# Six weight units of a conformer block in native fp32 instead of three cut products, and a new order of low parts, totals and the first Silu

## The chip, the cores and the metric

One Trainium2 chip, all 8 cores, one program; each core computes 128 of the 1024 output rows and reads all weights. The metric is device microseconds of one execution, of its slowest core. Five engines work side by side in a core and meet through semaphores: TensorE (PE in the profile, PEld its weight loads), VectorE (DVE), ScalarE (ACT), GpSimd (POOL) and SyncE (SP), which here issues the loads of weights.

## The reference, cut to what matters

One layer of a streaming encoder, all in fp32: half a SwiGLU FFN, three parallel branches with sigmoid gates, an output projection, half a second FFN, and a final RMSNorm. D is 1024, the FFN's inner width 2816.

```python
x = x + 0.5 * swiglu_ffn(rms_norm(x, ffn1_norm), ffn1_w_up, ffn1_w_down)
h = rms_norm(x, mix_norm)
u_conv, q, k, v, mq, g_logits = split(h @ w_in)
y_conv = silu(layer_norm(depthwise(glu(u_conv)))) @ conv_w_pw
y_att = chunked_attention(q, k, v, rel_bias) @ att_w_o
y_mem = memory_attention(mq, rms_norm(mem, mem_norm) @ mem_w_kv) @ mem_w_o
gates = sigmoid(g_logits + b_gate)
y = gates[0] * y_conv + gates[1] * y_att + gates[2] * y_mem
x = x + y @ w_out
x = x + 0.5 * swiglu_ffn(rms_norm(x, ffn2_norm), ffn2_w_up, ffn2_w_down)
return rms_norm(x, final_norm)
```

## The kernel before, in words

**Cut products.** Most products are not run in native fp32. Each operand is cut in two: a high part, which is the number rounded to `float32r`, and a low part, the rest. `step` (L660) then issues three matmuls: high by high, high by low, low by high. The high part of a weight is written by ACT (`split_hi`, L1129, its copy on L1139), the low part by DVE (`split_lo`, L1544, and `cut_lo`, L482, its subtraction on L485). Activations are cut in the same way: ACT rounds, DVE subtracts (`cut`, L1551, on L1552). Native fp32 stands in three places: the first group of the first FFN (L718, L730), the conv units (L849), and attention itself. A native matmul shows as two records in the trace.

**Units.** Weights come in units of 128x1024 fp32 (512 KB). Behind the first FFN they have running numbers: memory keys 0 to 3 (`U_MK`), memory values 4 to 7, conv 8 to 15, queries, keys and values 16 to 31, gates 32 to 55, mixes 56 to 67 (`U_MIX`), output projection 68 to 75 (`U_OUT`), second FFN 76 to 141 (`U_FFN2`). From the gates on a unit is two steps, so six matmuls of 128x512. A unit that is not cut is named by `is_cut` (L216); before, these are the conv units alone.

**Buffers.** SP (L598 to L615) loads the units in order into 8, later 16 raw slots. A slot is given free by the low part of its unit (L605), or, of a unit that is not cut, by PE's use of it (`w_used`, L608). SP waits in order, so a late slot holds all later loads. High and low parts live in four slots each (`CUT`); ACT may write a high part when PE has used the unit four earlier (`cut_before`, L221).

**Order.** Each engine has one written-out sequence of instructions with waits, and nothing reorders it. On PE, behind the first FFN: memory key unit 0, then `total()` (L697, L822; column sums of x squared, for the norm), key units 1 to 3, value units, conv units. The totals release ACT's `deviation` (L1172) and DVE's `normalise` (L1563), which writes for each half and row `scaled` (L1574), the low part of the row before (L1579) and, after every odd row of the first half, one low part of a value unit (L1581).

Behind the attention: `branch(i)` (L1006) multiplies a branch's output by two units, in the order of `MIX` (L151): conv, memory and attention for columns 0 to 511 (c = 0), then the same for c = 1. DVE's `mix(i)` (L1922) multiplies by the gate and adds to y. `turn_y(c)` (L1043) transposes half of y, ACT rounds it (`round_y`, L1465), DVE writes its low part (`cut_y`, L1936). Then the output units follow in `OUT_ORDER` (L156): (c, j) is column half c and row quarter j. When c = 0 is complete, DVE's `add_out(0)` (L1953) adds to x and multiplies by the norm's gain into `h2`; `turn_res(0)` (L1053) transposes that before the last output unit. `up2(g, js)` (L1077) multiplies the turned h2 by the up units of group g of the second FFN, `turn_hidden(g)` (L1092) and `down2(g)` (L1101) do the rest of the group. ACT's Silu of group g (L1523) waits for the fourth up unit of its group.

```python
for i in range(len(MIX)):                    # DVE, L1944
    if i == 5:
        cut_y(0)
    split_lo(U_MIX + 2 * i + 1 + CUT)
    mix(i)
split_lo(U_OUT + 1 + CUT)
cut_y(1)
```

Of the kernel before, what the change touches and what calls it, by code (L numbers as in the profile page):

```python
# [35 lines left out]
P = 128  # L36
# [113 lines left out]
CONV_BRANCH, ATT_BRANCH, MEM_BRANCH = 0, 1, 2  # L150
MIX = tuple((b, c) for c in range(2) for b in (CONV_BRANCH, MEM_BRANCH, ATT_BRANCH))  # L151
GATE_BANK = (1, 2, 0, 1, 2, 0)
MIX_BANK = (1, 2, 0, 3, 4, 5)
V_BANK = (4, 5, 6, 7, 0)

OUT_ORDER = ((0, 0), (0, 1), (1, 0), (1, 1), (0, 2), (0, 3), (1, 2), (1, 3))  # L156


def up_unit(base, g, s):
    return base + (s if g == 0 else 6 * g - 2 + s)  # L160


# [51 lines left out]


def is_cut(u):  # L216

    return not U_CONV <= u < U_Q


def cut_before(u):  # L221

    return u - CUT - (U_Q - U_CONV) if U_Q <= u < U_Q + CUT else u - CUT

# [16 lines left out]
def program(nc, a, y_out):  # L241
    bias_rows = nc.dram_tensor("bias_rows", (HEADS, P, LOC), F32, kind="Internal").ap()
    with ExitStack() as ctx:
        def sem(name):
            return ctx.enter_context(nc.semaphore(name))
# [113 lines left out]
        into = hid_regions[1]()  # L359
        yt_hi, yt_lo = into("yt_hi", [P, KT, P], F32R), into("yt_lo", [P, KT, P], F32R)  # L360
        into = hid_regions[0]()
# [36 lines left out]
        def bank(b):  # L398
            return ps[:, b * BANK:(b + 1) * BANK]
# [5 lines left out]
        def split(t):  # L405
# [52 lines left out]
            sem("logits_done"), sem("sig_done"), sem("y_part_done"), sem("y_done"))  # L458
        y_turned, yt_hi_done, yt_lo_done = sem("y_turned"), sem("yt_hi_done"), sem("yt_lo_done")

# [198 lines left out]
        def _(pe):  # L659
# [6 lines left out]
            def both(hi, lo, *at):  # L666
                return hi[at], lo[at]
# [146 lines left out]
            for t in range(MH):  # L814
                u = U_MK + t
                lo_wait(pe, u)

                pe.wait_ge(acc_done, KT * (GROUPS - 1) + 4 + t // 2 + 1)
                for k in range(KT):
                    mm = step(bank(4 + t)[:, 0:MEM], weight(u, k * P, P), both(mem_hi, mem_lo, ALL, k), k == 0, k == KT - 1)  # L820
                mm.then_inc(w_used, 1)
                if t == 0:  # L822

                    total()
# [157 lines left out]
            def values(n):  # L982
# [21 lines left out]
                mm.then_inc(pv_done, 1)  # L1004

            def branch(i):  # L1006

                operand = {CONV_BRANCH: (ct_hi, ct_lo), MEM_BRANCH: (om_hi, om_lo), ATT_BRANCH: (o_hi, o_lo)}[MIX[i][0]]
                if i < 3:

                    pe.wait_ge(logits_done, 4 + i)
                for j in range(2):
                    u = U_MIX + 2 * i + j
                    lo_wait(pe, u)
                    for k in range(2):
                        mm = step(bank(MIX_BANK[i]), both(*operand, ALL, 2 * j + k), weight(u, k * BANK, BANK),
                                  j == 0 and k == 0, j == 1 and k == 1)
                    mm.then_inc(w_used, 1)

# [20 lines left out]
            branch(4)  # L1040


            def turn_y(c):  # L1043
                pe.wait_ge(y_done, 3 * c + 3)
                for i in range(4):
                    k = 4 * c + i
                    mm = nc.tensor.transpose(bank(6 + c)[:, i * P:(i + 1) * P], y[:, k * P:(k + 1) * P], ident[:])
                mm.then_inc(y_turned, 1)

            turn_y(0)  # L1050
            branch(5)

# [6 lines left out]

            for n, (c, j) in enumerate(OUT_ORDER):  # L1060
                if n == 0:
                    pe.wait_ge(yt_lo_done, 1)
                elif n == 2:
                    turn_y(1)
                elif n == 4:
                    pe.wait_ge(yt_lo_done, 2)
                elif n == 7:
                    turn_res(0)
                u = U_OUT + n
                lo_wait(pe, u)  # L1070
                for i in range(2):
                    k = 2 * j + i
                    mm = step(bank(c), both(yt_hi, yt_lo, ALL, k), weight(u, i * BANK, BANK), k == 0, k == KT - 1)
                mm.then_inc(w_used, 1)


            def up2(g, js):  # L1077
                for j in js:
                    if g == 0:
                        pe.wait_ge(h2t_lo_done, j // 2 + 1)  # L1080
                    elif g >= 2 and j == 0:

                        pe.wait_ge(prod2_done, g - 1)
                    u = up_unit(U_FFN2, g, j)
# [27 lines left out]

            up2(0, range(1))
            turn_res(1)
            up2(0, range(1, 4))
            for g in range(GROUPS):
                if g + 1 < GROUPS:
                    up2(g + 1, range(2))
                if g < GROUPS - 1:
                    turn_hidden(g)  # L1120
                    up2(g + 1, range(2, 4))
                down2(g)
# [3 lines left out]
        def _(act):  # L1126
# [337 lines left out]

            def round_y(c):  # L1465
                act.wait_ge(y_turned, c + 1)
                copy(yt_hi[:, 4 * c:4 * c + 4, :].rearrange("p k c -> p (k c)"), bank(6 + c), yt_hi_done)

            split_hi(U_MIX + 9 + CUT)
            round_y(0)  # L1470
            split_hi(U_OUT + 2 + CUT)
            round_y(1)


# [16 lines left out]

            split_hi(U_OUT + 5 + CUT)
            load_table(ACT.Sqrt)
            split_hi(U_OUT + 6 + CUT)
            round_own(0)
            own_square(0, 0)
            split_hi(U_OUT + 8 + CUT)
            round_own(1)
            split_hi(U_FFN2 + 1 + CUT)
            own_square(0, 1)  # L1500
            own_deviation(0)
# [12 lines left out]
            for g in range(GROUPS):  # L1514
                if g >= 1:
                    split_hi(up_unit(U_FFN2, g, 1) + CUT)
# [24 lines left out]
        def _(dve):  # L1541
# [21 lines left out]
            def normalise():  # L1563
                for half in (1, 0):
# [6 lines left out]
                    for k in range(KT + 1):  # L1571
# [363 lines left out]

            def cut_y(c):  # L1936
                dve.wait_ge(yt_hi_done, c + 1)
                s = slice(4 * c, 4 * c + 4)
                cut(yt_lo[:, s, :].rearrange("p k c -> p (k c)"), bank(6 + c),
                    yt_hi[:, s, :].rearrange("p k c -> p (k c)"), yt_lo_done)  # L1940
# [56 lines left out]
            for g in range(GROUPS):  # L1997
                if g >= 1:
                    split_lo(up_unit(U_FFN2, g, 1) + CUT)
                    cut_hidden(g - 1)  # L2000
                split_lo(up_unit(U_FFN2, g, 3) + CUT)
                dve.wait_ge(silu2_done, g + 1)
# [23 lines left out]
def stream(inputs):  # L2026
# [54 lines left out]
    units += ffn(inputs["ffn2_w_up"], inputs["ffn2_w_down"],  # L2081
                 lambda gate, value: moving(np.concatenate([gate, value], axis=1)))
    assert len(units) == F_UNITS + UNITS
    return np.stack(units)
# [52 lines left out]
```

## Time and profile before

| what | us |
|---|---|
| three runs, median (lowest, highest) | 770.33 (769.26, 855.39) |
| the profiled execution | 769.5 |
| its span, slowest core | 767.7 |
| spans of the 8 cores | 765.0 to 767.7 |

The profile is that of the slowest core. The span runs from its first to its last instruction; the profiled execution's time is 1.8 us longer. Engines overlap, so busy times do not add up to the span; PE's matmuls overlap each other as well, since the end of one is modelled. The trace gives each instruction's start, its duration, and what ended the idle time before it.

### The profile page before, as it was taken

Reading aid. Unit: us, or ns where it says so; the run is one execution under the profiler, and the core shown is the slowest. Engines: PE = TensorE matmul, PEld = TensorE weight load, DVE = VectorE, ACT = ScalarE, POOL = GpSimd, SP = SyncE. Lnnn points to the kernel's source line nnn. Section 1 sums busy time; section 2 is a strip of 40 time slices with the busy share of each in tenths; the row PEclk is TensorE's granted clock in tenths of the full one; section 3 lists DMA queues with packets and bytes.
Section 4 is the critical chain, followed back from the end, with each engine's and each line's share of the span. In section 5 each row is a group of like instructions: output and inputs, shape, how many; then the busy total and the mean of one; then the engine's idle time right before and its main releaser. Section 6 shows DMA issues by size and latency. Waiting matters only on the chain.

```text
span 767.7 us, 11911 instructions; the slowest of 8 cores (765.0 to 767.7 us)
## 1 busy us (share of the span) xinstructions
PE 748.9 (98%) x4426; PEld 682.4 (89%) x4426; DVE 647.9 (84%) x892; ACT 403.7 (53%) x637; POOL 323.9 (42%) x220
## 2 busy tenths in 40 slices
PE   7999999999999999999999999999999998899996
PEld 5789999999999999999999998999876776688885
DVE  4889899988889898989896699699378889999996
ACT  3644464444444444444434355553366577887885
POOL 0348897877777868686868400200002300000000
PEclk9999999999999999999999999999999999999999
DMA  8347040504050404040404294792049888799991
GB/s 255 106 151 224 38 153 13 165 1 165 1 165 1 164 3 150 17 142 24 137 29 137 80 288 148 242 332 89 27 149 322 292 276 292 260 318 325 319 330 43
DMA packets 41697, 122.29 MB, mean 159 GB/s; under 512 B 3880, under 2 KB 4008, under 8 KB 41384
## 3 DMA queue, kind: packets, MB, share of 16 engines
q1 hardware_dynamic: 38304, 111.95, 44.8%
q10 hardware_dynamic: 3336, 9.59, 3.9%
q8 instruction: 35, 0.57, 0.3%
q14 instruction: 22, 0.18, 0.1%
HBM read 121.00 MB, written 3.15 MB: 162 GB/s over the span
## 4 chain that ended last, share of the span: by engine, by line
PE 80%; DVE 11%; issue 4%; ACT 3%; DMA 2%; SPq 0%; POOL 0%; ACTq 0%; DVEq 0%
PE ps L662 24%; PE ps L664 24%; PE ps L663 24%; DVE w_lo L485 5%; PE ps L718 3%; PE ps L849 2%; ACT w_hi L1139 1%; DMA x<-x_in 1%; DMA bias<-bias_rows 1%; DVE probs L1858 1%; DVE sq_sum L1560 1%; DVE vals L1884 0%; PE ps L1097 0%; DVE x L1723 0%; ACT probs L1410 0%
## 5 line engine op out<-in xcount | busy, mean ns | idle before, releaser
L662 PE MATMUL ps<-s_hi,f_hi 128*128 128x320 f32 x560 | 173.3, 309 | 0.0
L663 PE MATMUL ps<-s_lo,f_hi 128*128 128x320 f32 x560 | 173.0, 309 | 0.0
L664 PE MATMUL ps<-s_hi,f_lo 128*128 128x320 f32 x560 | 173.0, 309 | 0.0
L549 POOL TENSOR_TENSOR f_lo<-w_raw,f_hi 128x512 fp32r<-128x512 f32 x84 | 123.7, 1485 | 21.8 <-ACT f_hi L1148 21.8
L662 PE MATMUL ps<-hid_hi,f_hi 128*128 128x320 f32 x352 | 109.5, 311 | 0.2 <-DVE x L1723 0.2
L664 PE MATMUL ps<-hid_hi,f_lo 128*128 128x320 f32 x352 | 108.7, 309 | 0.0
L663 PE MATMUL ps<-hid_lo,f_hi 128*128 128x320 f32 x352 | 108.7, 309 | 0.0
L662 PEld LDWEIGHTS ps<-s_hi,f_hi 128*128 128x128 f32 x560 | 105.1, 188 | 0.1
L663 PEld LDWEIGHTS ps<-s_lo,f_hi 128*128 128x128 f32 x560 | 105.1, 188 | 0.1
L664 PEld LDWEIGHTS ps<-s_hi,f_lo 128*128 128x128 f32 x560 | 105.1, 188 | 0.0
L485 DVE TENSOR_TENSOR w_lo<-w_raw,w_hi 128x1024 fp32r<-128x1024 f32 x80 | 99.6, 1265 | 5.5 <-ACT w_hi L1139 4.1
L1148 ACT ACTIVATE f_hi<-w_raw 128x512 fp32r<-128x512 f32 x84 | 52.7, 630 | 84.2 <-PE ps L664 84.2
L549 POOL TENSOR_TENSOR f_lo<-sums_a,f_hi 128x512 fp32r<-128x512 f32 x50 | 76.8, 1547 | 45.2 <-ACT f_hi L1148 44.7
L1139 ACT ACTIVATE w_hi<-w_raw 128x1024 fp32r<-128x1024 f32 x80 | 83.8, 1055 | 22.0 <-PE ps L664 14.6
L1723 DVE SCALAR_TENSOR_TENSOR x<-ps,x 128x640 f32<-128x640 f32 x88 | 69.6, 815 | 19.8 <-PE ps L664 19.7
L633 POOL TENSOR_TENSOR bias<-bias,mask 128x640 f32<-128x640 f32 x8 | 15.3, 1924 | 166.5 <-DMA bias<-bias_rows 166.5
L549 POOL TENSOR_TENSOR f_lo<-sums_b,f_hi 128x512 fp32r<-128x512 f32 x50 | 74.3, 1498 | 21.9 <-ACT f_hi L1148 21.5
L1601 DVE TENSOR_TENSOR sums_b<-w_raw 128x512 f32<-128x512 f32 x50 | 70.9, 1429 | 9.2 <-POOL f_lo L549 9.2
L1601 DVE TENSOR_TENSOR sums_a<-w_raw 128x512 f32<-128x512 f32 x50 | 68.0, 1370 | 7.6 <-POOL f_lo L549 7.3
L485 DVE TENSOR_TENSOR w_lo<-w_wide,w_hi 128x1024 fp32r<-128x1024 f32 x54 | 66.1, 1247 | 6.1 <-ACT w_hi L1139 5.5
L662 PEld LDWEIGHTS ps<-hid_hi,f_hi 128*128 128x128 f32 x352 | 66.1, 188 | 0.4 <-issue 0.4
L663 PEld LDWEIGHTS ps<-hid_lo,f_hi 128*128 128x128 f32 x352 | 66.1, 188 | 0.0
(224 smaller groups left out, 1543.6 us busy)
## 6 DMA issues: line engine op xcount, KB each, us to landing
w_raw<-weights SPq DMA_DIRECT2D x153, 512.0 KB, 6.4
w_wide<-weights SPq DMA_DIRECT2D x54, 512.0 KB, 8.5
x<-x_in SPq DMA_DIRECT2D x8, 320.0 KB, 9.0
bias_rows<-rel_ext ACTq DMA_DIRECT2D x1, 2560.0 KB
bias<-bias_rows ACTq DMA_DIRECT2D x8, 320.0 KB, 7.6
gates<-b_gate ACTq DMA_DIRECT2D x1, 1536.0 KB, 13.1
mem_tok<-mem_in ACTq DMA_DIRECT2D x1, 1024.0 KB, 6.7
w_raw<-weights SPq DMA_DIRECT2D x2, 256.0 KB, 5.2
```

The costliest lines, as they stand in the source:

```text
L485: ops.tensor_tensor(in_two(w_lo[:, u % CUT, :]), raw(u), in_two(w_hi[:, u % CUT, :].bitcast(F32)), ALU.subtract).then_inc(done, 1)
L549: nc.gpsimd.tensor_tensor(f_lo[:, f_slot(p), :], whole_piece(p)[0], f_hi[:, f_slot(p), :].bitcast(F32), ALU.subtract).then_inc(f_lo_done, 1)
L633: nc.gpsimd.tensor_tensor(bias[:, h % 2, :], bias[:, h % 2, :], mask[:], ALU.add).then_inc(bias_masked, 1)
L662: nc.tensor.matmul(dst, sh, mh, start=start, stop=False)
L663: nc.tensor.matmul(dst, sh, ml, start=False, stop=False)
L664: return nc.tensor.matmul(dst, sl, mh, start=False, stop=stop)
L718: mm = nc.tensor.matmul(bank(n)[:, 0:HN], w_raw[:, s, k * P:(k + 1) * P], gained[:, k, half * HN:(half + 1) * HN], start=k == 0, stop=k == ...
L849: mm = nc.tensor.matmul(bank(t)[:, i * GATE_AT:i * GATE_AT + CROWS], w_raw[:, raw_slot(u)[0], k * P:(k + 1) * P], scaled[1][:, k, HN - CRO ...
L1139: nc.scalar.activation(in_two(w_hi[:, u % CUT, :]), raw(u), ACT.Copy).then_inc(w_hi_done, 1)
L1148: nc.scalar.activation(dst, src, ACT.Copy, scale=scale).then_inc(done, 1)
L1601: nc.vector.tensor_tensor(sum_of(q), b0, b1, ALU.add if op == "add" else ALU.subtract).then_inc(f_sum_done, 1)
L1723: nc.vector.scalar_tensor_tensor(out=split(x[:, d, :]), in0=halves(2 * ((d + 2) % 4)), scalar=0.5, in1=split(x[:, d, :]), op0=ALU.mult, op ...
```

## The change

Six units are no longer cut: the two of the conv branch for c = 1 (66, 67) and the output units at places 0, 1, 2 and 7. The conv branch of c = 1 goes to the end of `MIX`, and `OUT_ORDER` moves (1, 1) to the end. The native output units use the half c = 0 of y, which is copied in fp32 and not cut; the half c = 1 is cut. The transposes of the first half of y go between units 66 and 67. DVE writes the low parts of units 61 and 62 to 65 ahead of its first and second mix. In the second FFN the first two groups are read in turns of two units, so the second half of h2 is used two units later; the first Silu stands ahead of one rounding. At the memory keys the totals move behind unit 1, and the low parts of the value units stand after even rows.

```diff
-MIX = tuple((b, c) for c in range(2) for b in (CONV_BRANCH, MEM_BRANCH, ATT_BRANCH))
+MIX = ((CONV_BRANCH, 0), (MEM_BRANCH, 0), (ATT_BRANCH, 0), (MEM_BRANCH, 1), (ATT_BRANCH, 1), (CONV_BRANCH, 1))
-OUT_ORDER = ((0, 0), (0, 1), (1, 0), (1, 1), (0, 2), (0, 3), (1, 2), (1, 3))
+OUT_ORDER = ((0, 0), (0, 1), (1, 0), (0, 2), (0, 3), (1, 2), (1, 3), (1, 1))
+def up2_unit(g, s):
+    return U_FFN2 + 4 * (s // 2) + 2 * g + s % 2 if g < 2 else up_unit(U_FFN2, g, s)
+PLAIN = {*range(U_CONV, U_Q), U_OUT - 2, U_OUT - 1, U_OUT, U_OUT + 1, U_OUT + 2, U_OUT + 7}
 def is_cut(u):
-    return not U_CONV <= u < U_Q
+    return u not in PLAIN
 def cut_before(u):
-    return u - CUT - (U_Q - U_CONV) if U_Q <= u < U_Q + CUT else u - CUT
+    return next(v for v in range(u - CUT, -1, -CUT) if is_cut(v))
...
# PE
-                if t == 0:
+                if t == 1:
                     total()
...
+            def last_branch():
+                for j in range(2):
+                    if j == 1:
+                        turn_y(0)
+                    u = U_OUT - 2 + j
+                    pe.wait_ge(w_loaded[raw_slot(u)[0]], 16 * raw_count(u))
+                    for k in range(2):
+                        mm = nc.tensor.matmul(bank(MIX_BANK[5]), ct[:, 2 * j + k, :], raw(u)[:, k, :],
+                                              start=j == 0 and k == 0, stop=j == 1 and k == 1)
+                    mm.then_inc(w_used, 1)
...
-            turn_y(0)
-            branch(5)
+            last_branch()
             for n, (c, j) in enumerate(OUT_ORDER):
                 if n == 0:
-                    pe.wait_ge(yt_lo_done, 1)
+                    pe.wait_ge(yt_done, 1)
                 elif n == 2:
                     turn_y(1)
-                elif n == 4:
-                    pe.wait_ge(yt_lo_done, 2)
-                elif n == 7:
+                elif n == 3:
+                    pe.wait_ge(yt_lo_done, 1)
+                elif n == 6:
                     turn_res(0)
...
+                if is_cut(u):
+                    lo_wait(pe, u)
+                    for i in range(2):
+                        mm = step(bank(c), both(yt_hi, yt_lo, ALL, 2 * j + i - KT // 2), weight(u, i * BANK, BANK),
+                                  False, (c, j, i) == (0, 3, 1))
+                else:
+                    pe.wait_ge(w_loaded[raw_slot(u)[0]], 16 * raw_count(u))
+                    for i in range(2):
+                        mm = nc.tensor.matmul(bank(c), yt[:, 2 * j + i, :], raw(u)[:, i, :],
+                                              start=j == 0 and i == 0, stop=n == 7 and i == 1)
...
-            up2(0, range(1))
+            up2(0, range(2))
             turn_res(1)
-            up2(0, range(1, 4))
+            up2(1, range(2))
+            up2(0, range(2, 4))
             for g in range(GROUPS):
-                if g + 1 < GROUPS:
+                if 0 < g < GROUPS - 1:
                     up2(g + 1, range(2))
+                elif g == 0:
+                    up2(1, range(2, 3))
                 if g < GROUPS - 1:
                     turn_hidden(g)
-                    up2(g + 1, range(2, 4))
+                    up2(g + 1, range(2 if g > 0 else 3, 4))
                 down2(g)
# ACT
-            split_hi(U_MIX + 9 + CUT)
-            round_y(0)
-            split_hi(U_OUT + 2 + CUT)
-            round_y(1)
+            split_hi(U_OUT + 4)
+            act.wait_ge(y_turned, 1)
+            copy(yt[:].rearrange("p k c -> p (k c)"), bank(6), yt_done)
+            split_hi(U_FFN2 - 1)
+            act.wait_ge(y_turned, 2)
+            copy(yt_hi[:].rearrange("p k c -> p (k c)"), bank(7), yt_hi_done)
...
-                after(up_unit(U_FFN2, g, 3))
+                if g == 0:
+                    split_hi(U_FFN2 + 8)
+                    act.wait_ge(w_used, up2_unit(g, 3) + 1)
+                else:
+                    after(up2_unit(g, 3))
# DVE
-                        if half == 1 and k % 2 == 1:
-                            split_lo(U_MK + CUT + k // 2 + 1)
+                        if half == 1 and k % 2 == 0:
+                            split_lo(min(U_MK + CUT + k // 2 + 1, U_CONV))
...
-            for i in range(len(MIX)):
-                if i == 5:
-                    cut_y(0)
-                split_lo(U_MIX + 2 * i + 1 + CUT)
+            split_lo(U_MIX + 2 + CUT)
+            mix(0)
+            split_lo(U_MIX + 6 + CUT)
+            for i in range(1, 4):
                 mix(i)
-            split_lo(U_OUT + 1 + CUT)
-            cut_y(1)
+            split_lo(U_OUT + 4)
+            mix(4)
+            split_lo(U_OUT + 5)
+            mix(5)
+            split_lo(U_FFN2 - 1)
+            dve.wait_ge(yt_hi_done, 1)
+            cut(yt_lo[:].rearrange("p k c -> p (k c)"), bank(7), yt_hi[:].rearrange("p k c -> p (k c)"), yt_lo_done)
...
-                dve.wait_ge(w_used, U_OUT + 6 + 2 * c)
+                dve.wait_ge(w_used, U_OUT + 5 + 3 * c)
...
-            split_lo(U_OUT + 5 + CUT)
             add_out(0)
+            split_lo(U_FFN2 + 1)
             cut_own(0)
+            split_lo(U_FFN2 + 3)
             add_out(1)
-            split_lo(U_OUT + 7 + CUT)
             own_partial(0)
+            split_lo(U_FFN2 + CUT)
             cut_own(1)
-            split_lo(U_FFN2 + CUT)
             own_factor(0)
-            split_lo(U_FFN2 + 1 + CUT)
+            split_lo(U_FFN2 + 2 + CUT)
```

The order of the units in memory follows `MIX`, `OUT_ORDER` and the new turns of two on the host.

## Rows read from the trace of the kernel before

**Rows 1.** The page's first part: span, and busy time of each engine.

```profile
span 767.7 us, 11911 instructions; the slowest of 8 cores (765.0 to 767.7 us)
...
PE 748.9 (98%) x4426; PEld 682.4 (89%) x4426; DVE 647.9 (84%) x892; ACT 403.7 (53%) x637; POOL 323.9 (42%) x220
```

**Rows 2.** Waits after 640 us: who waited for whom, us, times, longest.

```profile
PE ps L662 <- DVE w_lo L485: 1.6, 3, 0.6
PE ps L1057 <- DVE h L1960: 1.1, 1, 1.1
```

**Rows 3.** One stretch: length, busy PE, PEld, DVE, ACT, POOL, clock, DMA share, GB/s.

```profile
650.00:655.00 5.00, 3.93 (x18) 2.99 (x19) 4.97 (x6) 2.95 (x4) 0.00 (x0) 1.00 0.89 295
```

**Rows 4.** Order of time on PE, mixes to second FFN: start, us, then the instruction.

```profile
638.92 0.40 PE L662 MATMUL ps<-w_hi,ct_hi 128*128 128x512 f32 x1
...
642.52 0.40 PE L662 MATMUL ps<-w_hi,om_hi 128*128 128x512 f32 x1
...
643.22 0.40 PE L662 MATMUL ps<-w_hi,om_hi 128*128 128x512 f32 x1
...
646.12 0.60 PE L1047 MATMUL ps<-ident,y 128*128 128x128 f32 x4
...
650.55 0.50 PE L662 MATMUL ps<-w_hi,yt_hi 128*128 128x512 f32 x1 [1.04 <-DVE yt_lo L1552]
...
662.88 0.66 PE L1057 MATMUL ps<-ident,h 128*128 128x128 f32 x4 [1.08 <-DVE h L1960]
...
678.07 0.40 PE L662 MATMUL ps<-w_hi,hid2t_hi 128*128 128x512 f32 x1
```

**Rows 5.** Native fp32: order of time on PE, and its weight loads grouped by form.

```profile
19.90 8.78 PE L718 MATMUL ps<-gained,w_raw 128*128 128x320 f32 x32
28.52 1.18 PE L685 MATMUL ps<-ones,rstd 128*128 128x4 f32 x10
...
476.09 4.51 PE L849 MATMUL ps<-scaled,w_raw 128*128 128x160 f32 x32
...
480.44 1.04 PE L858 MATMUL ps<-ident,x 128*128 128x128 f32 x8
...
L849 PEld LDWEIGHTS ps<-scaled,w_raw 128*128 128x128 f32 x128 | 17.5, 190 | 0.1
```

**Rows 6.** Order of time on DVE and ACT around y and h2.

```profile
646.21 2.36 DVE L485 TENSOR_TENSOR w_lo<-w_raw,w_hi 128x1024 fp32r<-128x1024 f32 x2
...
646.75 0.60 ACT L1148 ACTIVATE yt_hi<-ps 128x512 fp32r<-128x512 f32 x1 [1.52 <-PE ps L1047]
...
661.42 0.68 DVE L1956 TENSOR_TENSOR x_tok<-x_tok,ps 128x512 f32<-128x512 f32 x1
```

**Rows 7.** Order of time at the memory keys and values.

```profile
451.41 0.28 PE L662 MATMUL ps<-mem_hi,w_hi 128*128 128x256 f32 x1
...
455.22 1.34 PE L702 MATMUL ps<-sq_sum,ones 128*128 128x320 f32 x4 [0.85 <-DVE sq_sum L1560]
...
463.21 0.55 DVE L1574 SCALAR_TENSOR_TENSOR scaled<-x,params,rstd 128x320 f32<-128x320 f32 x1
...
463.79 0.47 ACT L1148 ACTIVATE h_hi<-scaled 128x320 fp32r<-128x320 f32 x1 [0.39 <-DVE scaled L1574]
...
464.17 1.04 ACT L1139 ACTIVATE w_hi<-w_raw 128x1024 fp32r<-128x1024 f32 x1
...
464.89 0.40 PE L662 MATMUL ps<-w_hi,mem_hi 128*128 128x512 f32 x1
```

**Rows 8.** Loads late in the second FFN: issues, time to landing, one use, one matmul before it.

```profile
727.91 9.12 SPq L615 DMA_DIRECT2D w_wide<-weights  x6
...
w_wide<-weights SPq DMA_DIRECT2D x6, 512.0 KB, 15.0
...
750.89 0.40 PE L664 MATMUL ps<-w_hi,h2t_lo 128*128 128x512 f32 x1
...
751.38 1.06 ACT L1139 ACTIVATE w_hi<-w_wide 128x1024 fp32r<-128x1024 f32 x1 [0.34 <-PE ps L664]
```

More of the change, by code:

```diff
@@ L359, in program @@
         into = hid_regions[1]()
-        yt_hi, yt_lo = into("yt_hi", [P, KT, P], F32R), into("yt_lo", [P, KT, P], F32R)
+        yt = into("yt", [P, KT // 2, P])
+        yt_hi, yt_lo = into("yt_hi", [P, KT // 2, P], F32R), into("yt_lo", [P, KT // 2, P], F32R)
         into = hid_regions[0]()
@@ L458, in program @@
             sem("logits_done"), sem("sig_done"), sem("y_part_done"), sem("y_done"))
-        y_turned, yt_hi_done, yt_lo_done = sem("y_turned"), sem("yt_hi_done"), sem("yt_lo_done")
+        y_turned, yt_done, yt_hi_done, yt_lo_done = (
+            sem("y_turned"), sem("yt_done"), sem("yt_hi_done"), sem("yt_lo_done"))
         res_done, res_sq_done, res_sum_done, res_std_done, res_rstd_done = (
@@ L1004, in values, with turn_y @@
                 mm.then_inc(pv_done, 1)
+            def turn_y(c):
+                pe.wait_ge(y_done, 3 * c + 3)
+                for i in range(4):
+                    k = 4 * c + i
+                    mm = nc.tensor.transpose(bank(6 + c)[:, i * P:(i + 1) * P], y[:, k * P:(k + 1) * P], ident[:])
+                mm.then_inc(y_turned, 1)
             def branch(i):
@@ L1040, in _ @@
             branch(4)
[L1043 to L1048, printed above, removed]
-            turn_y(0)
-            branch(5)
+            last_branch()
             def turn_res(c):
@@ L1061, in _ @@
                 if n == 0:
-                    pe.wait_ge(yt_lo_done, 1)
+                    pe.wait_ge(yt_done, 1)
                 elif n == 2:
                     turn_y(1)
-                elif n == 4:
-                    pe.wait_ge(yt_lo_done, 2)
-                elif n == 7:
+                elif n == 3:
+                    pe.wait_ge(yt_lo_done, 1)
+                elif n == 6:
                     turn_res(0)
                 u = U_OUT + n
[L1070 to L1073, printed above, removed]
+                if is_cut(u):
[8 more added lines that the diff above has]
+                                              start=j == 0 and i == 0, stop=n == 7 and i == 1)
                 mm.then_inc(w_used, 1)
@@ L1083, in up2 @@
                         pe.wait_ge(prod2_done, g - 1)
-                    u = up_unit(U_FFN2, g, j)
+                    u = up2_unit(g, j)
                     lo_wait(pe, u)
@@ L1462, in _ @@
                 nc.scalar.activation(gates[:, gate_cols(i)], gates[:, gate_cols(i)], ACT.Sigmoid).then_inc(sig_done, 1)
-            def round_y(c):
-                act.wait_ge(y_turned, c + 1)
-                copy(yt_hi[:, 4 * c:4 * c + 4, :].rearrange("p k c -> p (k c)"), bank(6 + c), yt_hi_done)
-            split_hi(U_MIX + 9 + CUT)
-            round_y(0)
-            split_hi(U_OUT + 2 + CUT)
-            round_y(1)
+            split_hi(U_OUT + 4)
[4 more added lines that the diff above has]
+            copy(yt_hi[:].rearrange("p k c -> p (k c)"), bank(7), yt_hi_done)
             def own_square(n, c):
@@ L1490, in round_own @@
                 copy(h2t_hi[:, 4 * c:4 * c + 4, :].rearrange("p k c -> p (k c)"), bank(4 + c), h2t_hi_done)
-            split_hi(U_OUT + 5 + CUT)
             load_table(ACT.Sqrt)
-            split_hi(U_OUT + 6 + CUT)
+            split_hi(U_FFN2 + 2)
             round_own(0)
             own_square(0, 0)
-            split_hi(U_OUT + 8 + CUT)
+            split_hi(U_FFN2 + CUT)
+            own_square(0, 1)
+            split_hi(U_FFN2 + 1 + CUT)
             round_own(1)
-            split_hi(U_FFN2 + 1 + CUT)
-            own_square(0, 1)
             own_deviation(0)
@@ L1515, in _ @@
                 if g >= 1:
-                    split_hi(up_unit(U_FFN2, g, 1) + CUT)
+                    split_hi(up2_unit(g, 1) + CUT if g > 1 else U_FFN2 + 9)
                     round_hidden(g - 1)
-                after(up_unit(U_FFN2, g, 3))
+                if g == 0:
[3 more added lines that the diff above has]
+                    after(up2_unit(g, 3))
                 if g >= 2:
@@ L1934, in mix @@
                     nc.vector.tensor_tensor(y[:, s], y[:, s], y_part[:], ALU.add).then_inc(y_done, 1)
[L1936 to L1940, printed above, removed]
             split_lo(U_MIX + 1 + CUT)
             cut_out(probs_of(ITEMS - 1)[0])
-            for i in range(len(MIX)):
-                if i == 5:
-                    cut_y(0)
-                split_lo(U_MIX + 2 * i + 1 + CUT)
+            split_lo(U_MIX + 2 + CUT)
+            mix(0)
+            split_lo(U_MIX + 6 + CUT)
+            for i in range(1, 4):
                 mix(i)
-            split_lo(U_OUT + 1 + CUT)
-            cut_y(1)
+            split_lo(U_OUT + 4)
[5 more added lines that the diff above has]
+            cut(yt_lo[:].rearrange("p k c -> p (k c)"), bank(7), yt_hi[:].rearrange("p k c -> p (k c)"), yt_lo_done)
             def add_out(c):
                 s = slice(c * BANK, (c + 1) * BANK)
-                dve.wait_ge(w_used, U_OUT + 6 + 2 * c)
+                dve.wait_ge(w_used, U_OUT + 5 + 3 * c)
                 nc.vector.tensor_tensor(x_tok[:, s], x_tok[:, s], bank(c), ALU.add).then_inc(res_done, 1)
@@ L1998, in _ @@
                 if g >= 1:
-                    split_lo(up_unit(U_FFN2, g, 1) + CUT)
+                    split_lo(up2_unit(g, 1) + CUT if g > 1 else U_FFN2 + 9)
                     cut_hidden(g - 1)
-                split_lo(up_unit(U_FFN2, g, 3) + CUT)
+                split_lo(up2_unit(g, 3) + CUT if g > 0 else U_FFN2 + 8)
                 dve.wait_ge(silu2_done, g + 1)
@@ L2080, in stream @@
     units += [out[4 * c + j] for c, j in OUT_ORDER]
-    units += ffn(inputs["ffn2_w_up"], inputs["ffn2_w_down"],
+    second = ffn(inputs["ffn2_w_up"], inputs["ffn2_w_down"],
                  lambda gate, value: moving(np.concatenate([gate, value], axis=1)))
+    units += [second[4 * g + s] for s0 in (0, 2) for g in range(2) for s in (s0, s0 + 1)] + second[8:]
     assert len(units) == F_UNITS + UNITS
```

## The prediction

> **What bounds the kernel now.** I read the page's first part, then the waits of the stretch after the attention, then that stretch in order of time. TensorE (PE) is busy 98% of the 767.7 us span and VectorE (DVE) 84% [rows 1]. So PE sets the end, and only two things can move it: the length of PE's own work, and the moments at which it stands still. The span is 1.8 us short of the profiled execution's 769.5 us; that difference holds what lies around it and I keep it. The median of the runs shown is 770.33 us, 0.8 above the profiled execution, with a lowest of 769.26; I add nothing for that.
>
> The waits after 640 us name three causes on PE: low parts that DVE writes (1.6 us), a transpose that waits for h2 (1.1) [rows 2], the low part of the turned y (1.04 in one stop [rows 4]). In 650 to 655 us PE is busy 3.93 of 5 us and DVE 4.97 [rows 3]: there DVE is the bound. A bracket understates a stall, because the end of a matmul is modelled; I use start to start instead. One cut matmul is three of 128x512: the starts 642.52 and 643.22 lie 0.70 us apart [rows 4], so a unit (two of them) costs PE 1.40 us. From unit 62 (start 638.92) to the first product of the second FFN's hidden rows, unit 84 (start 678.07), pass 39.15 us [rows 4]. In it stand 22 cut units, 30.8 us, and 18 transposes, four of which hold PE for about 0.45 us (0.60 with the drain of the last [rows 4]): 1.9 us. So 6.4 us of this stretch are waiting. Rows 4 show two of the six stops (650.55, 662.88).
>
> A second stop stands in the memory keys. Key unit 0 starts at 451.41 and the totals behind it at 455.22 [rows 7]. A key unit is 24 matmuls, 2.82 us: from the totals to the first value unit (464.89 [rows 7]) pass 9.67 us, which are the totals (1.2) and three key units. So PE was free at 454.2 and waited 1.0 us.
>
> **The change part by part.** *Native fp32, six units.* The trace has no native matmul with 512 columns. At 320 columns 32 records, two per matmul, take 28.52-19.90 = 8.62 us, 0.269 each; at 160 columns 32 records take 480.44-476.09 = 4.35 us, 0.136 each [rows 5]. That is 0.834 ns a column, so 0.430 at 512 and 0.86 a matmul, 1.72 a unit. Against 1.40 six units cost PE 6 x 0.32 = +1.9 us. Below, strict proportion to the 320-column row gives 0.431, the same. Above, each record could show its weight load, 0.190 us [rows 5]: 24 x 0.190 = +4.6 more. I take 1.9, because at 160 columns a record of 0.136 already hides a load of 0.190.
>
> The Trainium skill (TensorE: Matmul & The Clock Gate, section "Weight-path perf modes") says that the fast weight load is off for FP32 weights, and its section "LDWEIGHTS" gives columns/1.2 ns, an estimate of 107 ns a load. By that rule, if nothing hid it, 24 loads would add 2.6 us and the sum would be 768.1. The 160-column records leave no room for it.
>
> What the six units give back: six roundings on ScalarE (ACT) and six low parts on DVE, which follow each other at 2.36-1.22 = 1.14 us [rows 6], so 6.8 us, and one low part of y (0.68, as another DVE pass of that shape [rows 6]). DVE was the bound, so this and the new order decide how much of the 6.4 us goes. I walk it. Unit 62 starts at 638.92 as before. DVE now does lo(61), first mix, lo(62) to lo(65), and the next mixes; at 1.14 us a part from 635.5 lo(63) is ready at 639.7 and lo(65) at 641.9, while PE wants them at 640.3 and 643.1. The stops at low parts go. Native unit 66 covers 644.5 to 646.2; y's first half is ready at 644.6, so the transposes follow at once and the next native unit (646.7 to 648.5) hides ACT's copy, which starts 0.63 after the transposes and takes 0.60 [rows 6]. The stop at 650.55 goes, with no low part to wait for. Units 68 and 69 end at 651.9; y's second half is ready at 651.0. Behind those transposes native unit 70 (to 654.1) covers rounding and low part, ready at 653.9. This margin is 0.2 us. Cut units 71 and 72 end at 656.9. Next PE turns h2 behind unit 73 (to 658.3). DVE sees a finished matmul 0.49 us after its last start (750.89 to 751.38 [rows 8]), 0.26 after its end in the pipeline; then add and product, 1.47 us to PE (661.42 to 662.88 [rows 4, 6]): ready at 658.65. Here a stop of 0.3, 0.4 with its restart, stays of the 1.24. Unit 74 and native 75 end at 662.3. Units 76 and 77 then cover the second half of h2 (ready 664.5, wanted 665.1), where before one unit stood there. From there parts 80 and 82 come some 0.1 late each, and the first turned hidden tile waits 0.25 for Silu and product: moving Silu ahead of one rounding (1.05 us) keeps that small. Unit 84 starts at 674.6 instead of 678.07.
>
> Check by sum: 16 cut units 22.4, six native 10.3, transposes 1.9, left-over waits with restarts 1.1: 35.7 against 39.15. **Gain 3.5 us.** Bounds: 4.5 if no wait is left; 2.0 if the thin margins (0.2 at the second half of y, 0.7 at h2) all break at a restart each.
>
> *Totals behind the second key unit.* PE does unit 1 in the gap and starts the totals at 457.03, 1.81 late. ACT's deviation, DVE's reciprocal and the first scaled row move by 1.81 too. In exchange the low parts of the value units move one row up: the first starts at 461.98. Each next one waits for a rounding that ACT can only begin after the odd row: row to rounded row 463.79-463.21 = 0.58, to the weight's rounding 0.38, that 1.04, a signal 0.03, then the part's own 1.14 [rows 7, 6]: 3.2 us apart, where PE needs one per 2.80. Low parts are ready at 463.2, 466.4, 469.6, 472.8; PE, 1.0 earlier than before, wants them at 463.9, 466.7, 469.5, 472.4. So it waits about 0.5 in the third and fourth, and the conv units start at 475.6 instead of 476.09 [rows 5]. **Gain 0.5 us**; bounds 1.0 (nothing late) and -0.6 (0.2 more per link). ACT's and DVE's normalise ends 2.8 us later; that is hidden: the copies of the values are wanted by the third conv tile at about 485 and come at 483.7.
>
> *Mix order, loads.* Gates, branches and weights are only renamed; nothing is counted. SP gives slots behind native units free when PE has used them, not when DVE has: loads of 82 to 86 go out 0.5 to 2 us later, that of 91 at 662 instead of 660.4. Cover: a load late in the run lands 15 us after its issue [rows 8], and ACT rounds unit 138 at 751.38; it is the third of six issues that begin at 727.91 and end 9.12 later [rows 8], so it went out near 731 and landed some 5 us ahead. The load of unit 93 no longer waits for a low part at 667.5, so the queue starts earlier; I count 0.
>
> Sum: 769.5 - 3.5 - 0.5 = **765.5 us**, a gain of 0.5%. About 2% is what a measurement of this kernel can tell from no change, so my verdict is "within".
>
> **Rivals.**
> 1. *Only chains moved.* The stops are latency chains (DVE to PE to ACT to DVE), not a full DVE. For it: ACT's copy and DVE's low part sit in turn behind PE's transposes [rows 6]. Against it: DVE's 4.97 of 5 us [rows 3]. Then the stops at y and h2 stay (3 us of the 6.4) and the native price is paid: 3.4 - 1.9 + 0.5 = 2.0 gained, 767.5.
> 2. *Open weight loads, the one on the other side.* Place: the 12 native matmuls. Price: 0.190 a record, 1.24 a matmul. Everything else gives 6.4 - 1.1 + 0.5 = 5.8 us, so it decides from 0.70 + 5.8/12 = 1.18 us a matmul; at 1.24 the time is 765.5 + 4.6 = 770.1, slower than before. For it: a native matmul needs two records, each with a load. Against it: the 160-column records.
> 3. *Loads become the bound.* At 15 us from issue to landing the queue is full late in the FFN. If landings do not move while PE comes 4 us earlier, only 1 us of the 5 is left; with 2 us lost at the slots of 82 to 91 PE waits about 1: 766.5.
> 4. *It does not do what it says*: order of low parts without effect at the keys, both key edits cancel: 766.0, inside the forecast's 764 to 767.
>
> **How the numbers follow.** Forecast 0.62 (764 to 767), rival 1 0.14, rival 2 0.05, rival 3 0.09, more gain than walked (all waits gone, 763.9 and less) 0.10. The range reaches down to 763.4, just beyond 4.5 + 1.0 gained with noise, and up to 768.6, past rivals 1 and 3; left out are rival 2 and tails. Faster by over 2% needs 15 us where at most 7.4 us of waiting is there: 0.01. Slower by over 2% would need 2.5 us a native matmul, twice the price of rival 2: 0.02.
>
> **What would show it.** Right: native 512-column records 0.43 apart; PE's waits on low parts after 640 us under 0.5 us; no wait on the low part of y; a short one on h2 (0.3); the first hidden product at about 674.1 (with the 0.5 of the keys); conv units at about 475.6; the loads' slack still positive at the end. Wrong: records 0.6 apart; a PE wait for ACT's copy of y; PE waiting for roundings that wait for a DMA.

## The result, and the profile after

The changed kernel takes 765.4 us in the median against 770.0 of the kernel before beside it: a ratio of 0.9946, 95% interval 0.9935 to 0.9957, so 4.2 us (3.3 to 5.0) less, which is "within 2%". The forecast was 765.5. Four of the runs below (e1 to e4) met a chip whose mean granted clock was at most 0.96 on every core in every run, those of the kernel before included (803.6 us); nothing is read from them, and three were repeated.

The page of the changed kernel, first part, answers to [rows 1]; its slowest cores are 3 and 6, 763.1 us, the rows are those of core 3, and the profiled execution took 764.9.

```profile
span 763.1 us, 11868 instructions; the slowest of 8 cores (761.3 to 763.1 us)
...
PE 749.7 (98%) x4414; PEld 680.4 (89%) x4414; DVE 641.2 (84%) x885; ACT 397.1 (52%) x631; POOL 320.7 (42%) x220
```

PE is busy 0.8 us longer over a span 4.6 us shorter, and DVE 6.7 us less. The stretch 650 to 655 us, by length, busy PE, PEld, DVE, ACT, POOL, clock, DMA share, GB/s, answers to [rows 3]:

```profile
650.00:655.00 5.00, 5.00 (x20) 3.02 (x19) 2.67 (x3) 2.08 (x3) 0.00 (x0) 1.00 0.81 272
```

PE fills it, DVE is half idle. On PE in order of time (start, us, instruction; a row with x4 holds the records of one native unit or four transposes), the answer to [rows 4]:

```profile
637.70 0.42 PE L674 MATMUL ps<-w_hi,om_hi 128*128 128x512 f32 x1
...
643.32 1.88 PE L1047 MATMUL ps<-w_raw,ct 128*128 128x512 f32 x4
645.04 0.60 PE L1022 MATMUL ps<-ident,y 128*128 128x128 f32 x4
645.48 1.88 PE L1047 MATMUL ps<-w_raw,ct 128*128 128x512 f32 x4
647.20 3.60 PE L1099 MATMUL ps<-w_raw,yt 128*128 128x512 f32 x8
650.63 0.60 PE L1022 MATMUL ps<-ident,y 128*128 128x128 f32 x4
651.07 1.88 PE L1099 MATMUL ps<-w_raw,yt 128*128 128x512 f32 x4
652.73 0.50 PE L674 MATMUL ps<-w_hi,yt_hi 128*128 128x512 f32 x1
...
656.79 0.40 PE L676 MATMUL ps<-w_hi,yt_lo 128*128 128x512 f32 x1
657.29 0.66 PE L1078 MATMUL ps<-ident,h 128*128 128x128 f32 x4
...
666.68 0.40 PE L676 MATMUL ps<-w_hi,h2t_lo 128*128 128x512 f32 x1
667.12 0.47 PE L674 MATMUL ps<-w_hi,h2t_hi 128*128 128x512 f32 x1
...
672.80 0.40 PE L676 MATMUL ps<-w_hi,h2t_lo 128*128 128x512 f32 x1
673.26 0.50 PE L674 MATMUL ps<-w_hi,hid2t_hi 128*128 128x512 f32 x1
```

No row carries a bracket: no stop is left that the view shows. A native unit takes 645.04-643.32 = 1.72 us; the eight records of two units take 650.63-647.20 = 3.43 us, 0.429 each. Three short stops remain, seen from start to start, where 0.23 us is free running: 0.50 ahead of the transposes of h2, 0.44 ahead of unit 80, 0.46 ahead of the first product of hidden rows. Behind a stop the next two starts lie about 0.1 us further apart than 0.23; this is called the restart. From unit 62 (637.70) to that product (673.26) pass 35.56 us, where before there were 39.15.

At the keys, PE and then DVE, the answer to [rows 7]:

```profile
451.14 0.28 PE L674 MATMUL ps<-mem_hi,w_hi 128*128 128x256 f32 x1
...
456.75 1.24 PE L714 MATMUL ps<-sq_sum,ones 128*128 128x320 f32 x4
...
468.78 0.40 PE L676 MATMUL ps<-w_hi,mem_lo 128*128 128x512 f32 x1
469.21 0.50 PE L674 MATMUL ps<-w_hi,mem_hi 128*128 128x512 f32 x1
...
471.88 0.40 PE L676 MATMUL ps<-w_hi,mem_lo 128*128 128x512 f32 x1
472.39 0.50 PE L674 MATMUL ps<-w_hi,mem_hi 128*128 128x512 f32 x1
...
475.29 4.51 PE L861 MATMUL ps<-scaled,w_raw 128*128 128x160 f32 x32
```

```profile
464.75 1.23 DVE L497 TENSOR_TENSOR w_lo<-w_raw,w_hi 128x1024 fp32r<-128x1024 f32 x1 [0.23 <-ACT w_hi L1169]
...
467.93 1.23 DVE L497 TENSOR_TENSOR w_lo<-w_raw,w_hi 128x1024 fp32r<-128x1024 f32 x1 [0.23 <-ACT w_hi L1169]
```

The totals follow key unit 1 with no stop. The low parts come 3.18 us apart, each held 0.23 us by its rounding, and PE stops before the third value unit (0.43 from start to start) and the fourth (0.51). From the first key matmul to the first conv matmul pass 24.15 us, before 476.09-451.41 = 24.68.

The end is made up of 35.56 for 39.15 (-3.6), the keys (-0.5), and -0.5 of small differences elsewhere, where nothing was changed and another core is shown: -4.6 between the two profiled spans. The median spans of the eight cores, 766.5 and 762.6 us, lie 3.9 apart.

The loads late in the second FFN, in the rows of [rows 8]: issues on SP's queue, median time from issue to landing, one use on ACT.

```profile
723.27 11.93 SPq L627 DMA_DIRECT2D w_wide<-weights  x6
```

```profile
w_wide<-weights SPq DMA_DIRECT2D x5, 512.0 KB, 17.3
```

```profile
746.78 1.06 ACT L1169 ACTIVATE w_hi<-w_wide 128x1024 fp32r<-128x1024 f32 x1 [0.34 <-PE ps L676]
```

A load now lands 17.3 us after its issue, not 15.0. Unit 138, rounded at 746.78, landed at 744.09: 2.7 us ahead, where before it was 5.0. No rounding of this stretch waits for its load, but half of the slack is spent.

### The profile page after: what moved, and what is told of

Read it like the earlier page. It is cut to its first block, busy times and chain, and to the rows that moved or that the text cites. A ratio compares the mean times of both kernels' runs of the same rounds, so it can differ in the third digit from the quotient of the medians.

```text
span 763.1 us, 11868 instructions; the slowest of 8 cores (761.3 to 763.1 us)
## 1 busy us (share of the span) xinstructions
PE 749.7 (98%) x4414; PEld 680.4 (89%) x4414; DVE 641.2 (84%) x885; ACT 397.1 (52%) x631; POOL 320.7 (42%) x220
## 4 chain that ended last, share of the span: by engine, by line
PE 76%; DVE 11%; issue 3%; POOL 3%; DMA 3%; ACT 3%; SPq 0%; DVEq 0%; ACTq 0%
PE ps L674 23%; PE ps L676 23%; PE ps L675 23%; DVE w_lo L497 3%; POOL f_lo L561 2%; PE ps L861 2%; PE ps L730 2%; ACT w_hi L1169 1%; DMA x<-x_in 1%; DMA bias<-bias_rows 1%; PE ps L1099 1%; DVE s_lo L555 1%; DMA w_raw<-weights 1%; DVE sums_b L1632 1%; DVE probs L1889 1%
## 5 line engine op out<-in xcount | busy, mean ns | idle before, releaser
L497 DVE TENSOR_TENSOR w_lo<-w_raw,w_hi 128x1024 fp32r<-128x1024 f32 x75 | 94.0, 1272 | 6.6 <-ACT w_hi L1169 5.3
L1169 ACT ACTIVATE w_hi<-w_raw 128x1024 fp32r<-128x1024 f32 x75 | 78.6, 1056 | 18.4 <-PE ps L676 13.9
```

What stands on the lines that cost most here:

```text
L497: ops.tensor_tensor(in_two(w_lo[:, u % CUT, :]), raw(u), in_two(w_hi[:, u % CUT, :].bitcast(F32)), ALU.subtract).then_inc(done, 1)
L1169: nc.scalar.activation(in_two(w_hi[:, u % CUT, :]), raw(u), ACT.Copy).then_inc(w_hi_done, 1)
```

## The experiments

**DVE's load given back (e5).** The changed kernel, with six passes of a low part's size on DVE, on tiles nobody needs, where the low parts of the native units stood:

```diff
-            for i in range(1, 4):
...
+            def extra(n):
+                for _ in range(n):
...
+                    nc.vector.tensor_tensor(unused[:], g_ffn2[:], g_fin[:], ALU.subtract).then_inc(extra_done, 1)
...
+            for i in range(1, 3):
                 mix(i)
+            extra(1)
+            mix(3)
+            extra(2)
             split_lo(U_OUT + 4)
             mix(4)
+            extra(2)
...
             split_lo(U_FFN2 + 1)
+            extra(1)
             cut_own(0)
```

> The changed kernel with six DVE passes of the size of a low part (128x1024, the difference of two gain tiles into a tile that nobody reads) at the places where the low parts of the six native units stood: one ahead of mix 3, two behind it, two behind mix 4, one ahead of the low part of the first half of h2. PE's work and order stay. Theory, DVE was the bound and its relief by 6.8 us pays for the native units: the second half of y comes 5.7 us later, PE stops there for about 4.8 us, the low part behind it costs about 0.5 more, the sixth pass about 1: 6 us more than the changed kernel (5 to 7), so slower than the kernel before by about 1.5. Rival, the stops were latency chains through PE, ACT and DVE, and DVE has room: under 1 us more.

Measured: 772.7 us, ratio to before 1.0038 (1.0022 to 1.0054), so about 7 us more than the changed kernel. PE in order of time, then windows of the same stretch (the seventh figure is the granted clock):

```profile
655.36 1.12 PE L1024 MATMUL ps<-ident,y 128*128 128x128 f32 x4 [4.54 <-DVE y L1967]
656.26 3.62 PE L1101 MATMUL ps<-w_raw,yt 128*128 128x512 f32 x4
...
664.70 0.66 PE L1080 MATMUL ps<-ident,h 128*128 128x128 f32 x4
```

```profile
648.00:650.00 2.00, 2.00 (x6) 0.95 (x5) 1.97 (x3) 1.13 (x2) 0.00 (x0) 1.00 0.68 203
...
652.00:654.00 2.00, 0.00 (x0) 0.00 (x0) 2.00 (x3) 0.00 (x0) 0.00 (x0) 1.00 0.93 313
654.00:656.00 2.00, 0.64 (x3) 0.65 (x4) 1.97 (x3) 0.00 (x0) 0.00 (x0) 0.51 0.35 141
...
659.00:660.00 1.00, 1.00 (x3) 0.48 (x2) 0.00 (x0) 0.00 (x0) 0.00 (x0) 0.50 0.00 0
660.00:661.00 1.00, 1.00 (x4) 0.74 (x4) 0.00 (x0) 0.00 (x0) 0.00 (x0) 0.56 0.00 0
661.00:662.00 1.00, 1.00 (x6) 0.82 (x5) 0.00 (x0) 0.00 (x0) 0.00 (x0) 1.00 0.68 57
```

The stop on y is the one expected (transposes 4.7 us later than in the changed kernel), with DVE busy all through it. What was not expected is the clock: behind the stop PE runs at half speed until about 660.8, and the native unit takes 3.4 us instead of 1.7. From these transposes to those of h2 pass 9.34 us instead of 6.66, 2.7 more, for which 0.5 had been counted (the low part of y now hides behind the slow unit). The granted clock fell to 0.50 on all eight cores, and on two of them, this slowest one among them, it stayed low for longer: the stretch from unit 62 to the first product of hidden rows takes 43.2 us here and 41.9 to 42.3 on the six others, against 35.56 in the changed kernel. The sixth pass cost 0.2, not 1. The chain rival (under 1 us) falls: DVE had no room.

**The order alone (e6).** The kernel before, all units cut, with the low parts of 61 to 65 ahead of two mixes:

```diff
+            split_lo(U_MIX + 2 + CUT)
+            mix(0)
+            split_lo(U_MIX + 6 + CUT)
-            for i in range(len(MIX)):
+            for i in range(1, len(MIX)):
```

> The kernel before with one edit: the low parts of units 61 to 65 stand ahead of mixes 0 and 1 as in the changed kernel; all units are cut, everything else is as before. Theory, DVE is full from 640 to 651 us, so the order alone only moves the stop: PE's stops on the low parts of units 63 and 65 go (about 2 us), and the stop on the low part of y, which DVE reaches at the same moment as before, grows by as much: 0 to 0.4 us less than before. Rival, the order is what frees PE: 1.5 to 2 us less, the stop at the low part of y stays near 1 us.

Measured: 770.5, ratio 1.0007 (0.9997 to 1.0017). PE in order of time:

```profile
639.79 0.39 PE L662 MATMUL ps<-w_hi,ct_hi 128*128 128x512 f32 x1
...
645.96 0.66 PE L1047 MATMUL ps<-ident,y 128*128 128x128 f32 x4 [0.42 <-DVE y L1934]
647.10 0.50 PE L662 MATMUL ps<-w_hi,o_hi 128*128 128x512 f32 x1 [0.48 <-DVE w_lo L485]
...
651.89 0.50 PE L662 MATMUL ps<-w_hi,yt_hi 128*128 128x512 f32 x1 [1.40 <-DVE yt_lo L1552]
...
679.43 0.40 PE L662 MATMUL ps<-w_hi,hid2t_hi 128*128 128x512 f32 x1
```

The two stops of before on low parts (the last at 644.62) are gone, and new ones stand on y and on the next low part, while that on the low part of y grows from 1.04 to 1.40. The stops moved down the stretch, on to more places than I had named, and their sum did not shrink: from unit 62 (639.79) to the first product of hidden rows pass 39.64 us, 0.5 more than before; the expected 0 to 0.4 us less did not come. The order alone gains nothing while DVE is full (busy 4.96 and 4.93 of 5 us from 645 and from 650 us).

**The order undone in the changed kernel (e8; first as e4).**

```diff
-            split_lo(U_MIX + 2 + CUT)
-            mix(0)
-            split_lo(U_MIX + 6 + CUT)
-            for i in range(1, 4):
+            for i in range(4):
+                split_lo(U_MIX + 2 * i + 1 + CUT)
                 mix(i)
```

> The changed kernel, with DVE's low parts of units 61 to 65 again in turn with the mixes (as before), the native units kept. DVE has room from the native units, so here the order should count: PE waits again for the low parts of units 63 and 65 (before: 0.9 us each with the restart); the later chain on DVE is not delayed, so the short stops on h2 and at unit 80 shrink: 0.8 to 1.8 us more than the changed kernel. Rival, the six saved low parts are all that counts and the order is nothing: under 0.3 us more. Rival, the later mixes come late as well: 2.5 us more or worse.

Measured: 767.1, ratio 0.9967 (0.9954 to 0.9980), against 0.9946: 1.6 us more. PE in order of time:

```profile
639.86 0.50 PE L674 MATMUL ps<-w_hi,om_hi 128*128 128x512 f32 x1 [0.53 <-DVE w_lo L497]
...
643.45 0.50 PE L674 MATMUL ps<-w_hi,o_hi 128*128 128x512 f32 x1 [0.53 <-DVE w_lo L497]
```

Two stops, 0.7 us and a restart of 0.1 each, and nothing given back later: the short stops on h2 and at unit 80, which I had expected to shrink, stayed. The stretch from unit 62 to the first product of hidden rows takes 37.14 us, 1.6 more than in the changed kernel. With native units on, the order is worth 1.6 us; without them, nothing (e6). The gains of the parts, each measured alone, do not add up to the gain of the whole.

**The totals alone (e12; first as e2).** The kernel before with `if t == 1` for the totals and nothing else.

> The kernel before with the totals behind key unit 1, the low parts of the value units left after odd rows. If the totals alone bring the gain at the keys: each low part starts one row later (0.87 us) than in the run with both edits, but its rounding is then ready and they follow each other at 2.9 instead of 3.2 us, so PE waits about 0.4 us ahead of the first value unit and about 0.1 ahead of each next; the first conv matmul comes at the same distance from the first key unit as in the changed kernel (within 0.2 us), 0.3 to 0.6 less than before. If the early low parts are needed for it: PE waits 0.9 more, and the distance is that of before or 0.4 more.

Measured: 768.9, ratio 1.000 (0.9989 to 1.0010), too wide to tell 0.5 us. The trace tells it:

```profile
464.94 0.47 PE L662 MATMUL ps<-w_hi,mem_hi 128*128 128x512 f32 x1 [0.39 <-DVE w_lo L485]
...
476.34 0.84 PE L849 MATMUL ps<-scaled,w_raw 128*128 128x160 f32 x5
```

One stop ahead of the first value unit, then low parts 2.87 us apart. The first key matmul of this run stands at 452.11, so the distance is 24.23 us: 0.45 of the 0.53 us come from the totals alone, 0.08 from the earlier low parts. (These are the slowest cores; the medians of the distance over the eight cores, 24.60 before, 24.24 here and 24.15 in the changed kernel, give 0.36 and 0.09.) Both edits without the rest were to be measured in e1:

> The kernel before with the two edits at the memory keys alone (totals behind key unit 1, low parts of the value units after even rows). Theory of the prediction: PE fills its 1.0 us stop with key unit 1 and waits about 0.5 us for low parts in the third and fourth value unit: 0.5 us less than before (0.3 to 0.8), the first conv matmul 0.5 us earlier, the stretch after 640 us as before. Rival, nothing is late at the value units: 1.0 us less and no wait of PE on a low part. Rival, the later row chain takes it all back: 0 or slower by up to 0.6.

It is one of the four runs that are not read (802.8 us, beside 803.6), so what both edits do alone was not settled by a run of its own; the distances above stand in its place.

**Roundings ahead (e7; first as e3): the lowest time of the study.** The changed kernel, with ACT's rounding of the first two value units and DVE's low parts one place earlier:

```diff
-            split_hi(U_MK + CUT)
-            deviation()
             split_hi(U_MK + 1 + CUT)
+            deviation()
+            split_hi(U_MK + 2 + CUT)
...
-                    split_hi(U_MK + i // 2 + 2 + CUT)
+                    split_hi(U_MK + i // 2 + 3 + CUT)
...
+                        split_lo(U_MK + CUT + 1)
                         dve.wait_ge(std_done, 2)
...
-                            split_lo(min(U_MK + CUT + k // 2 + 1, U_CONV))
+                            split_lo(min(U_MK + CUT + k // 2 + 2, U_CONV))
```

> The changed kernel, with ACT's roundings of the first two value units ahead of its deviation and of its first row (in time in which it stands idle), and each low part one place earlier on DVE (the first ahead of the reciprocal, where DVE waits 1.56 us). If the left-over 0.7 us of PE at the value units (two stops with a restart each) hang on the chain row, rounding, rounding of the weight, low part: no wait of PE on a low part between 455 and 476 us and 0.7 us less than the changed kernel (0.5 to 0.9), 0.64% under the kernel before. Rival, the loads of the second FFN set the end by now: PE is 0.7 earlier at 476 us and the end moves by less than 0.3.

Measured: 764.5, ratio 0.9937 (0.9924 to 0.9949), 0.7 us below the changed kernel's ratio. The two intervals overlap; the trace, PE and then DVE, shows the place:

```profile
451.39 0.28 PE L674 MATMUL ps<-mem_hi,w_hi 128*128 128x256 f32 x1
...
474.87 4.51 PE L861 MATMUL ps<-scaled,w_raw 128*128 128x160 f32 x32
```

```profile
455.25 3.50 DVE L497 TENSOR_TENSOR w_lo<-w_raw,w_hi 128x1024 fp32r<-128x1024 f32 x3
459.52 2.15 DVE L1601 RECIPROCAL rstd<-std 128x320 f32<-128x320 f32 x1 [0.78 <-ACT std L1204]
```

DVE makes three low parts in a row and uses half of its old wait for the deviation. The distance falls from 24.15 to 23.48 us, by 0.67, and no stop is left at the value units.

**The loads' slack (e9 and e10).** Three more loads of 512 KB in SP's queue, in the changed kernel and in the kernel before:

```diff
+AGAIN = (94, 108, 122)
...
+                if u in AGAIN:
...
+                    sp.dma_start(again[:], a["weights"][F_UNITS + u]).then_inc(again_loaded, 16)
```

> The changed kernel with three more loads of 512 KB on SP's queue (units 94, 108 and 122 once more, into a tile that nobody reads). In the changed kernel a late weight lands 2.5 us before ACT rounds it (units 136 to 140), and landings follow each other 1.3 to 1.8 us apart. Theory, the change ate half of the loads' slack: three loads move the last landings by about 4.8 us, 2.3 more than the slack: 1.5 to 3 us more than the changed kernel, PE waits behind roundings that wait for a load from unit 120 on. Rival, the queue has room (it is SP's slots, not the transfers, that set the landings): under 0.5 us more.

> The kernel before with the same three more loads. Its late weights land 5.0 to 5.5 us before they are rounded, so the 4.8 us of three loads just fit: 0 to 0.5 us more than the kernel before. Rival, the loads have no slack to speak of in either kernel: as many us more here as in the changed kernel.

Measured: on the changed kernel 767.1, ratio 0.9970 (0.9960 to 0.9981), 1.9 us more than without; on the kernel before 769.6, ratio 1.0007 (0.9997 to 1.0017). ACT in order of time in the first, behind the third load:

```profile
729.90 1.06 ACT L1182 ACTIVATE w_hi<-w_wide 128x1024 fp32r<-128x1024 f32 x1 [1.25 <-DMA w_wide<-weights]
```

From unit 126 on (expected: from 120 on) every rounding there waits for its load. In the kernel before the roundings catch up with the landings only at unit 134. So three loads used up the slack of 5.0 us at unit 138 at a price that cannot be told from none, and the 2.7 us that the change has left of it at a price of 1.9.

**The first Silu behind the rounding (e11).**

```diff
-                if g == 0:
-                    split_hi(U_FFN2 + 8)
-                    act.wait_ge(w_used, up2_unit(g, 3) + 1)
-                else:
-                    after(up2_unit(g, 3))
+                after(up2_unit(g, 3))
```

> The changed kernel with ACT's rounding of unit 84 again ahead of the first Silu of the second FFN. In the changed kernel the Silu starts at 670.18 us on PE's last up product (ACT idle 0.71 us ahead of it). The rounding can start at 669.5, takes 1.05, so the Silu starts 0.4 us later, and PE's transposes of the first hidden tile, which hardly wait there, stop for 0.4 to 0.6 with a restart; unit 84's low part is ready sooner, which gives back 0.2: 0.2 to 0.5 us more than the changed kernel, inside the spread of a run, so it is to be read from the trace. Rival, the full 1.05 us shows: 1 us more. Rival, unit 84's first product waits for the turned hidden rows in any case and nothing changes.

Measured: 765.1, ratio 0.9952 (0.9934 to 0.9970), no difference from the changed kernel (0.9946) that can be told. ACT, then PE:

```profile
667.49 2.94 ACT L1169 ACTIVATE w_hi<-w_raw 128x1024 fp32r<-128x1024 f32 x3
670.34 0.46 ACT L1550 ACTIVATE silu<-ps,xcol 128x256 f32<-128x256 f32 x1
```

```profile
672.82 0.40 PE L676 MATMUL ps<-w_hi,h2t_lo 128*128 128x512 f32 x1
673.05 0.39 PE L674 MATMUL ps<-w_hi,hid2t_hi 128*128 128x512 f32 x1
```

The third rounding starts as early as 669.4 and delays the Silu by 0.16 us only. Unit 84's low part then comes sooner on DVE, and with it the low part of the hidden rows behind it, so PE's stop there (673.26 in the changed kernel) goes: 0.2 us earlier. My expectation had the wrong sign; the moved Silu bought nothing.

## Why the prediction was right, and where it was not

*Native price: right.* 0.429 us a record where 0.430 was reckoned, 1.72 us a unit. The records grouped by form show two weight loads a matmul, 0.190 us each, and no idle time of PE ahead of these records: all of the loads lie beside the matmuls:

```profile
L1099 PEld LDWEIGHTS ps<-w_raw,yt 128*128 128x128 f32 x12 | 2.2, 190 | 2.4 <-issue 2.4
```

Rival 2, open loads, falls with it; the estimate by the Trainium skill (TensorE: Matmul & The Clock Gate, sections "Weight-path perf modes" and "LDWEIGHTS") fell with the same row, since nothing of a load shows.

*The stretch of the mixes: right in size and cause.* 35.56 us against 35.7. That DVE was the bound, and that native units pay because they take low parts from it, is shown from both sides: the passes given back cost more than the whole gain (e5), the order without relief gains nothing (e6), and the order with relief is worth 1.6 us (e8). Rival 1, chains, would have kept the stops at y; none is there. What no run separates is how much of the 3.6 us the low part of y's first half gives, which is no longer written and so no longer waited for, and how much the turns of two units in the second FFN give, behind which the stop of 0.57 us at 667.66 (on a low part) is gone. The stop on h2 came as walked (0.27, with its restart 0.35, for 0.3 and 0.4), and the second half of h2 shows none. The thin margin at the second half of y held: DVE ends that low part at 652.67 and PE starts on it at 652.73.

*The end of that stretch: the sum right, its place wrong.* 0.1 for the low part of each of units 80 and 82 and 0.25 on Silu and product were expected. That of unit 80 cost 0.3 with its restart, that of unit 82 and Silu nothing, and 0.3 was lost one step later, on the low part of the hidden rows, which stands behind unit 84's low part on DVE. The step "moving Silu ahead of one rounding keeps that small" failed: e11 shows that the rounding had room ahead of it, and that the move itself made the later stop. The 0.49 us from a matmul's last start to DVE is read from a row of ACT; on DVE in the changed kernel it is 0.44.

*The keys: right in size.* 0.53 us for 0.5, with low parts 3.18 apart for 3.2 and stops ahead of the third and fourth value unit as walked (0.2 and 0.3, and 0.1 of restart each). But the walk gave the low parts' move a weight that it hasn't: without it the gain is 0.45 on the slowest core (e12).

*Loads counted at 0: right for the time, too calm for the next step.* PE's waits behind 640 us name none. Rival 3, in which they become the bound, left 1 us of slack; 2.7 of 5.0 are left at unit 138, and e9 shows what three loads more then cost.

*The sum.* The interval of the measured gain (3.3 to 5.0 us) holds the 4.0 of the forecast. In part that is luck: at the end of the stretch 0.5 us were lost that were not foreseen and 0.35 foreseen ones were not.

## What to carry to other kernels

Where an engine beside the bound one is full, first take work from it, even at a price on the bound engine (1.9 us on PE for 6.8 on DVE here), and only then reorder; an order by itself moves the stop to the next place. Price each part with the other parts on, since their gains don't add up. And look at the slack of the loads after every gain: part of the time won on the compute engine is taken from it, here 2.3 of 5.0 us.

## What the runs showed of the hardware that was not expected

In e5 the granted clock fell from 1.00 to 0.50, its lower level, 1.2 GHz, while PE stood still for 4.5 us: the windows from 654 us on stand at 0.51 and 0.50, the first at 1.00 again is that from 661, and native records came 0.86 us apart, not 0.43. From the stop's end to the transposes of h2 this took 2.7 us more than in the changed kernel. The Trainium skill (TensorE: Matmul & The Clock Gate, section "What's actually happening") names the same two levels and gives the lower one to an idle PE; the windows above agree. The longest stop of the kernel before behind its first 20 us was shorter and left the clock at 1.00:

```profile
595.66 0.50 PE L662 MATMUL ps<-w_hi,h_hi 128*128 128x512 f32 x1 [1.60 <-DVE w_lo L485]
...
590.00:600.00 10.00, 8.40 (x40) 5.98 (x38) 7.92 (x12) 5.88 (x9) 1.68 (x2) 1.00 1.00 323
```

In the same kernel a stop of 1.88 us ahead of 10.87, with one of 0.32 three us earlier, was followed by a granted clock of 0.50 from 12 to 15 us. From which length on a stop costs clock is not shown.
